# HGRN states in HBM with the four heads of a block side by side per key row

### What is the reference?

```python
def step(S, xs):                       # S: (sequences, heads, key, value)
    ...
    o = jnp.einsum('nhts,nhsv->nhtv', A, vc) + jnp.einsum('nhtk,nhkv->nhtv', qc * jnp.exp(b), S)
    S_new = jnp.exp(bC)[..., None] * S + jnp.einsum('nhsk,nhsv->nhkv', kc * jnp.exp(bC[:, :, None, :] - b), vc)
    return S_new, o
```

### What was edited?

In HBM the states change their order from (sequence, head, key, value) to (block, sequence, key, head of the block, value). A key row of a block's four heads is then one run of 2 KB in place of four runs of 512 bytes. The buffers on the chip keep their layout, and the reordering is done on the host.

```diff
-    shg_d = din("shgrn", (NSEQ, 8, P, P))
+    shg_d = din("shgrn", (2, NSEQ, P, 4 * P))
...
-    hgp_d = dout("hgrn_p", (8, P, P))
+    hgp_d = dout("hgrn_p", (2, P, 4 * P))
...
-    hgs_d = dout("hgrn_s", (NSEQ, 8, P, P))
+    hgs_d = dout("hgrn_s", (2, NSEQ, P, 4 * P))
...
-        st_d = lambda d, nq: d[nq % NSEQ, nq // NSEQ * 4:nq // NSEQ * 4 + 4].rearrange("h k v -> k h v")
+        st_d = lambda d, nq: d[nq // NSEQ, nq % NSEQ]
+        flat = lambda t: t.rearrange("k h v -> k (h v)")
...
-            e.dma_start(out=S0f[nq % 4], in_=st_d(shg_d, nq)).then_inc(S0f_in[nq % 4], 16)
+            e.dma_start(out=flat(S0f[nq % 4]), in_=st_d(shg_d, nq)).then_inc(S0f_in[nq % 4], 16)
...
-                    e.dma_start(out=S0f[(nq + 3) % 4], in_=st_d(shg_d, nq + 3)).then_inc(S0f_in[(nq + 3) % 4], 16)
+                    e.dma_start(out=flat(S0f[(nq + 3) % 4]), in_=st_d(shg_d, nq + 3)).then_inc(S0f_in[(nq + 3) % 4], 16)
...
-                e.dma_start(out=st_d(hgs_d, nq), in_=S0f[nq % 4]).then_inc(S0f_out[nq % 4], 16)
+                e.dma_start(out=st_d(hgs_d, nq), in_=flat(S0f[nq % 4])).then_inc(S0f_out[nq % 4], 16)
...
-                    e.dma_start(out=hgp_d[4 * hb:4 * hb + 4].rearrange("h k v -> k h v"), in_=W[0][:, 4 * hb:4 * hb + 4, :]).then_inc(hgp_out, 16)
+                    e.dma_start(out=hgp_d[hb], in_=flat(W[0][:, 4 * hb:4 * hb + 4, :])).then_inc(hgp_out, 16)
```

More of the change, by code:

```diff
@@ L1827, in make_in_maps @@
             "cvc": cvc,
-            "shgrn": np.ascontiguousarray(np.asarray(inp["state_hgrn"])[0, c * NSEQ:(c + 1) * NSEQ]),
+            "shgrn": np.ascontiguousarray(np.asarray(inp["state_hgrn"])[0, c * NSEQ:(c + 1) * NSEQ].reshape(NSEQ, 2, 4, P, P).transpose(1, 0, 3, 2, 4)).reshape(2, NSEQ, P, 4 * P),
             "wt": wt,
@@ L1855, in assemble @@
         conv_s[0, c * NSEQ:(c + 1) * NSEQ, 22:30] = np.asarray(r["conv_sn"]).reshape(1024, NSEQ, LS).transpose(1, 2, 0)
-        hg_s[0, c * NSEQ:(c + 1) * NSEQ] = r["hgrn_s"]
+        hg_s[0, c * NSEQ:(c + 1) * NSEQ] = np.asarray(r["hgrn_s"]).reshape(2, NSEQ, P, 4, P).transpose(1, 0, 3, 2, 4).reshape(NSEQ, 8, P, P)
         if hf == 1:
             conv_p[0, b] = np.asarray(r["conv_p"])[:, 2:32].T
-            hg_p[0, b] = r["hgrn_p"]
+            hg_p[0, b] = np.asarray(r["hgrn_p"]).reshape(2, P, 4, P).transpose(0, 2, 1, 3).reshape(8, P, P)
         else:
```

### What did one profiled run look like?

The page is one execution under the profiler, slowest core; times in us unless marked ns, Lnnn a source line. Parts: engine busy times, 40 slices in busy tenths (PEclk is TensorE's granted clock), DMA queues, the critical chain, the costliest instruction groups (busy, mean ns, idle before and its releaser), DMA issues.

```text
span 1656.5 us, 29738 instructions; the slowest of 8 cores (1639.0 to 1656.5 us)
## 1 busy us (share of the span) xinstructions
PE 1561.4 (94%) x10436; PEld 917.0 (55%) x10436; DVE 639.5 (39%) x1120; ACT 537.3 (32%) x1115; POOL 224.0 (14%) x315
## 2 busy tenths in 40 slices
PE   3989999999896979999899999999999999999997
PEld 1544544555564557765455566666666666665443
DVE  2764433486542145545533342222222222222153
ACT  3644543473552244454323331111111111111222
POOL 1000000256343001111111000101010101101000
PEclk9999999999998999999999999999999999999999
DMA  9805131457877748878986344344444434446862
GB/s 221 273 38 90 26 64 26 91 122 149 160 146 166 155 113 149 139 139 162 174 158 107 65 96 77 60 75 64 71 69 67 72 63 76 78 80 111 172 229 102
DMA packets 94012, 186.09 MB, mean 112 GB/s; under 512 B 12304, under 2 KB 56592, under 8 KB 89104
## 3 DMA queue, kind: packets, MB, share of 16 engines
q0 software_dynamic: 39248, 116.41, 42.8%
q1 hardware_dynamic: 54624, 67.79, 13.2%
HBM read 274.67 MB, written 22.54 MB: 179 GB/s over the span
## 4 chain that ended last, share of the span: by engine, by line
PE 79%; DMA 8%; ACT 4%; DVE 4%; issue 3%; SPq 1%; POOL 0%; DVEq 0%; ACTq 0%; POOLq 0%
PE dps L633 75%; DMA hgrn_s<-S0f 3%; DMA wu<-wt 2%; DMA xr<-x 1%; DMA S0f<-shgrn 1%; DMA xt<-x 1%; DMA xm<-mem 1%; DVE fb L1233 1%; ACT xs L929 0%; PE aav L633 0%; PE asc L633 0%; PE sav L633 0%; PE tp L661 0%; SPq L1629 0%; PE ssc L788 0%
## 5 line engine op out<-in xcount | busy, mean ns | idle before, releaser
L633 PE MATMUL dps<-hT,wu 128*128 128x384 bf16 (+2 forms) x5376 | 931.0, 329 | 10.8 <-DVE qT L1259 5.0
L633 PEld LDWEIGHTS dps<-hT,wu 128*128 128x128 bf16 x5376 | 517.1, 98 | 363.9 <-issue 25.8
L1120 ACT ACTIVATE gt<-dps,cols 128x384 f32<-128x384 f32 x144 | 83.7, 581 | 464.4 <-PE dps L633 464.3
L1544 POOL DMA_DIRECT2D wu<-wt x132 | 71.5, 544 | 905.9 <-PE dps L633 840.5
L1471 DVE SCALAR_TENSOR_TENSOR tt<-gt,dps 128x384 f32<-128x384 f32 x96 | 53.2, 555 | 262.6 <-PE dps L633 262.6
L633 PE MATMUL dps<-wu,merged 128*128 128x512 bf16 x576 | 126.3, 382 | 2.0 <-DVE xr L1480 2.0
L633 PEld LDWEIGHTS dps<-wu,merged 128*128 128x128 bf16 x576 | 56.7, 99 | 71.4 <-issue 4.7
L1469 DVE SCALAR_TENSOR_TENSOR acc<-gt,dps 128x384 f32<-128x384 f32 x48 | 26.6, 555 | 145.7 <-PE dps L633 145.7
L633 PE MATMUL dps<-wu,hT 128*128 128x512 bf16 x288 | 68.0, 391 | 4.6 <-DMA wu<-wt 4.3
L633 PE MATMUL dps<-aconv,wu 128*128 128x384 bf16 x384 | 70.2, 326 | 0.0
L633 PE MATMUL dps<-ao,wu 128*128 128x384 bf16 x384 | 70.2, 326 | 0.0
(11 more groups left out here) (197 smaller groups left out, 1547.7 us busy)
## 6 DMA issues: line engine op xcount, KB each, us to landing
wu<-wt POOLq DMA_DIRECT2D x132, 512.0 KB, 6.5
wu<-w_proj POOLq DMA_DIRECT2D x48, 256.0 KB, 5.6
xt<-x SPq DMA_DIRECT2D x9, 1024.0 KB, 11.2
xr<-x SPq DMA_DIRECT2D x9, 1024.0 KB, 8.9
xt<-xprev SPq DMA_DIRECT2D x8, 1024.0 KB, 5.8
S0f<-shgrn SPq DMA_DIRECT2D x32, 256.0 KB, 4.0
hgrn_s<-S0f SPq DMA_DIRECT2D x32, 256.0 KB, 3.6
wu<-w_kv POOLq DMA_DIRECT2D x16, 512.0 KB, 7.0
```

Source lines behind the costliest of these rows:

```text
L633: ins = e.matmul(out=out, lhsT=l, rhs=r, start=(i == 0), stop=(i == n - 1))
L1120: e.activation(out=gt[n % 2], in_=dps[bank_of[d_no[s]]][:, 0:384], func=AF.Tanh, scale=0.5, bias=cols[:, C_BGATE + i * 16 + f:C_BGATE + i ...
L1544: e.dma_start(out=view, in_=src).then_inc(sem, 16)
```

### What were the times without the change?

| | us |
|---|---|
| median of 3 runs | 1660.03 |
| lowest run | 1659.2 |
| span of the profiled execution (core 5) | 1656.5 |
| spans of cores 0 to 7 in it | 1652.0, 1640.9, 1639.0, 1653.0, 1647.0, 1656.5, 1651.9, 1641.0 |
| TensorE matmul busy | 1561.4 |
| median landing of a 512 KB load of input weights | 6.5 |
| VectorE / ScalarE / GpSimd busy | 639.5 / 537.3 / 224.0 |

### What was expected?

The prediction took TensorE as the bound in the two HGRN stages (294 to 531 us), with state transfers costing time only where it waits. From a gain between 4 and 11.6 us it took 7: 1660 - 7 = 1653 us, range 1643 to 1662.

### What happened to the run time?

New time over old: 0.9973, so close to no change.

| | before | after |
|---|---|---|
| median, us (13 runs each) | 1660.10 | 1656.11 |
| ratio of after to before | | 0.9973, 95% interval 0.9962 to 0.9984 |

The change takes 0.27% off, about 4.5 us (2.7 to 6.3).

The account below looks back on a forecast made before the run.

Parts of the forecast that it names:

- Bytes stay, 25,344 packets go, and landings among weight loads shrink rather than typical ones: State transfers, HGRN stages: 66 of 256 KB in 128 runs, not 512; 25,344 of 54,624 packets go; contended landings shrink.
- A stall of about 11.6 us on the slowest core, most of which goes: TensorE, 497 to 513 us: 9.8 us idle behind a store and load, plus 1.8 us slower matmuls; most should go.
- Core 5 holds the end until cores 0, 3 and 6, 3.5 to 4.6 us before it, take over, if their stalls are others: Kernel end: if those cores' stalls are others, the maximum falls by about 4 us before one of them decides.
- the bound of about 4 us: Kernel end: the low end of the gain, if cores 0, 3 or 6 then decide the maximum.
- 7 us, 1653 us: Whole kernel: gain taken as 7 us, between 4 and 11.6, so 1660 - 7 = 1653 us.
- Long runs might delay a weight load that TensorE awaits: Rival, DMA engines: 2 KB runs delay an awaited weight load 6.5 us, old stall only moved; 1666.5 us.

### Why was the prediction right about the time, and where it was off?

**The main cause.** The kernel gains 4.5 us (ratio 0.9973, interval 0.9962 to 0.9984) because a state transfer is cut into 128 runs instead of 512 and therefore lands sooner when it shares the DMA engines with the weight loads. With the new order kept but cut into 512 runs again, by a gap behind each head, the kernel took 1.0007 times the old time (0.9993 to 1.0022); with the same kind of gap behind runs of 2 KB it took 0.9978 (0.9955 to 1.0001). The longest landing of a state load on a core was 16.3 to 22.0 us before, 18.6 to 20.3 us with 512 runs in the new order, 12.9 to 15.4 us with 256, 9.2 to 12.0 us with 128 and gaps, and 9.0 to 11.7 us after. That the number of runs sets these landings is shown without overlap; that they make up the whole difference in time is less sharp. The kernel with 512 runs in the new order also took 574 ns to issue a load (380 before, 339 after), and by an estimate from the chains of waits of core 5, with 4.5 us of such issues against 3.2, that cost it 1 to 2 us.

**"Bytes stay, 25,344 packets go, and landings among weight loads shrink rather than typical ones": right.** The page counts 29,280 packets for 54,624. Median landings of loads and stores were 4.0 and 3.6 us and are 3.7 and 3.8 us; the packets' engine time is 13.0% of the span against 13.2%. Mainly the tail shortened. That the weight loads make the tail shows in the packets: no state transfer without weight packets beside it took longer than 5.4 us before or 4.8 us after. In 12 us beside 1.4 to 1.5 MB of weights, SyncE's queue moved 0.53 MB on core 5 before and 0.77 MB after. This is the point to learn from: the medians would have shown no effect at all.

The Trainium skill bears on it in two places. Its page "DMA: Bandwidth & Descriptors", section "Specifications", puts the least transfer for line rate at 512 B. By that threshold alone one would expect little from longer runs. For a transfer that lands undisturbed this agrees with the traces: the shortest load landing of core 5 was 2.7 us in 512 byte runs and is 2.4 us in 2 KB runs. Among weight loads the measurement differs: the longest load landing of core 5 was 21.4 us and is 11.5, and the measurement decides. The same page of the Trainium skill, section "Queues, rings and completion order", says that an engine takes turns between the queues that have work for it, a packet of several descriptors at a time. Longest landings that rise with the number of runs agree with turns of that kind; no run here shows the turns themselves.

**"A stall of about 11.6 us on the slowest core, most of which goes": mechanism right, size too large.** The slowest core was core 5. Its sample stage, from the first bf16 state copy to the last state update, fell from 232.1 to 225.0 us, by 7.1. Its first stall, between 497 and 513 us, nearly went (9.76 us of TensorE idle became 2.01), in part by luck: the load that took 13.23 us before ran beside a weight load, and after the change it fell between two of them and took 4.3. In the next window idle time rose from 3.02 to 4.61 us and the granted clock was 0.85 instead of 0.95, behind a store that took 12.61 us to land among weight loads. Late landings became shorter and did not go away: in the mean of the cores the longest load landing fell from 20.3 to 10.4 us, the longest store landing from 14.8 to 10.7. With three quarters of the state bytes left out as well, the longest load landings were still 7.7 to 9.3 us, so most of what is left of a late landing seems not to be a matter of the transfer's own bytes; whether its 128 runs or the traffic around it hold it up was not tried.

**"Core 5 holds the end until cores 0, 3 and 6, 3.5 to 4.6 us before it, take over, if their stalls are others": the bound of about 4 us came out by luck.** The measured gain was 4.5 us. But the stalls of cores 3 and 6 were of the same kind: before, TensorE waited there 7.0 and 6.5 us for a state copy, and after, 3.6 and 0.5. And the order of the cores is not fixed: in 28 executions of the kernel before, each of the eight cores ended last at least once, core 5 twice, so one execution's distances between cores are no bound for the next. In the mean of those 28 and of 11 after, the slowest core came down from 1658.5 to 1654.5 us, while the quickest, at 1639.8 and 1640.7 us, did not gain. In the one profiled execution after, core 6 gained 4.8 us in the stage, lost 4.1 in the stretches behind it and so held the end at 1651.1 us; why those were longer was not tried.

**"7 us, 1653 us": the term that was mis-sized is the share of the stall that goes from the time of the core that ends last.** It was chosen as 7 between bounds of 4 and 11.6, and measured as 4.5 us; the time was 1656.11. More seems to be there: with a quarter of the state traffic the kernel took 0.9935 of the old time (0.9904 to 0.9967, three executions), and TensorE waited for no state copy on any core.

**"Long runs might delay a weight load that TensorE awaits": not seen.** In the sample stage TensorE waited for no weight load on any core, before or after; in the whole kernel it waited 6.8 us for input weights on core 5 before and 4.0 us after. What could not be settled is how the gain divides: long loads alone gave 0.9983 (0.9968 to 0.9999), long stores alone 0.9981 (0.9966 to 0.9997), each about 3 us, together 4.5.

### What carries over to other kernels?

When transfers on one queue compete with a busy second queue, look at the landings that fall beside that queue's traffic, not at the medians: longer runs in HBM shortened the longest load landings by about half and the longest store landings by more than a quarter, while median, bytes and engine time stayed. Then ask which of them TensorE waits for; the longest one on core 5, 21.4 us, held up nothing. Ask also whether the same core ends last every time: a stall of 11.6 us on one core of one execution was no measure of the time, which fell by 4.5 us. For a difference of a few us on 8 cores, one profile names the mechanism but does not size it; that takes timed runs.

### What did the runs show that was not expected?

Of two neighbouring cores 2n and 2n+1 one is usually the slower, and not always the same one. In the kernel with 512 runs in the new order one core of each pair took 221.6 to 222.1 us for its sample stage (cores 0, 3, 4, 6) and the other 229.2 to 231.7 us (cores 1, 2, 5, 7), and the slower one was each time the one that began the stage later, by 0.5 to 1.7 us, each counted from its own first instruction. Before the change it was so in all four pairs, and over the seven executions profiled with full state traffic in 23 of 28 pairs. With a quarter of the state traffic the two stages of a pair differ by at most 3.6 us. The spans say the same over many executions: the two cores of a pair end 10.8 us apart in the mean of 28 executions before, 8.1 us in 11 after, and 5.2 us in three with a quarter of the state traffic; the quicker ones end at 1643.7 us both before and after, the slower ones at 1654.5 and 1651.8. This suggests that the pair contends for something in this stage; what it is, and whether the later start is cause or sign, was not tried.
